# The sample token's query-times-state product computed by VectorE from a turned copy of the state, in place of eight TensorE products

## The chip, the cores and the metric

The kernel runs on the 8 cores of one Trainium2 chip, one program on all of them with different data. The metric is device microseconds of the slowest core. TensorE (PE) does the matmuls, VectorE (DVE) and ScalarE (ACT) the elementwise work, GpSimd (POOL) a little of it, and SyncE (SP) issues most DMA transfers. Each engine works through its own list of instructions in order, and engines wait for each other on semaphores.

## The reference, cut to what matters

One layer of a decoder with two token mixers. For the 2048 prompt tokens and for one sample token per core, the normalised input is multiplied by `w_in`; from the parts come q, k, v, gates and the inputs of a short convolution. Three output products follow (`pc`, `pm`, `out`), and a last normalisation. For a sample token the matrix memory does one step, with `C` of 4 heads x 256 values x 128 keys:

```python
s = jnp.einsum('bhtd,bhsd->bhts', qc, kc) * Dm
num = w_int[..., None] * jnp.einsum('bhvd,bhtd->bhtv', C, qc) + jnp.einsum('bhts,bhsv->bhtv', s, vc)
den = w_int * jnp.einsum('bhd,bhtd->bht', n, qc) + jnp.sum(s, axis=-1)
h = num / jnp.maximum(jnp.abs(den), jnp.exp(-m_t))[..., None]
C_new = f_end[..., None, None] * C + jnp.einsum('bhs,bhsv,bhsd->bhvd', w_end, vc, kc)
```

With one token, `num` is also `C_new` times q; that is how the kernel before takes it. The kernel after takes it as written here: the old `C` times q, scaled by the forget factor, plus v times the input factor times k.q. Both write `C_new` out.

## The kernel before

The work is a list of 132 jobs, `JOBS`, numbered j. A job has a 512 KB block of weights or tokens. SP loads it into one of four buffers `operand_raw` (`load`, L274), ACT writes its rounded high part `operand_hi` (`hi`, L393), DVE its low part `operand_lo` (`lo`, L588), and PE multiplies: for most jobs 8 x 3 products of 128x258 into one PSUM bank (`product`, L978). ACT and DVE work three jobs ahead of PE on the two parts. `load(j)` waits until the low part of job j-4 is written. The loops of all engines run over the same j; at the top of iteration j, ACT does `hi(j+3)` and DVE `lo(j+3)`, then each does `side(j)` (the work beside the products) and then `evacuate(j)`, which reads the job's bank. Jobs 0 to 13 are token tiles, 14 to 31 q, k and gates, 32 to 45 the outer products of the prefix, 46 to 53 v (`V0` = 46), then gates and convolution up to 107, and 108 to 131 the three output products.

The banks of the later jobs are 0, 1, 2 in turn. So job 94 writes the bank that job 91 wrote, and PE waits before it for `bank_read0`, which the evacuation of job 91 raises. Job 91 is the last `b` row of the convolution: DVE evacuates it (L647, `conv<-conv,bank`), waits for its own result, and then raises the semaphore. Jobs 92 to 107 are gates (`gm`, `gc`), evacuated by ACT alone (L443).

The sample token's state is handled by `decode(at)`, called from `side` at `DECODE_AT`: stages 0, 1, 2, 3 and 4 at jobs 91, 94, 97, 99 and 101. In stage 0, DVE makes new n and n times q and multiplies `C_sample` (`CD`, keys on the 128 partitions, 1024 values along the row) by the forget factor (L796). In stage 1, PE sums n.q over the partitions (L1085) and DVE adds v times k to the state (L803, four operations) and makes the reciprocal of the denominator. In stage 2, PE multiplies the state by q, eight products of one column (L1090), and DVE scales the result. Stages 3 and 4 normalise it and multiply it into the gate `GA`. DVE code of an iteration stands between `lo(j+3)` and `evacuate(j)`:

```python
lo(j + AHEAD)
...
side(j)        # decode(DECODE_AT[j]) is the last but a few lines of it
evacuate(j)
```

`link(ins)` makes DVE wait for its own instruction before the next one. `KWT` and `ACC` (`k_weighted_tile`, `k_weighted_sum`) are used by the outer products only, and by the normaliser sum (`n_mm`, in PE's `side(47)`). The order of all engines is written out by hand; nothing is scheduled by a tool.

Of the kernel before, what the change touches and what calls it, by code (L numbers as in the profile page):

```python
# [23 lines left out]
F32 = mybir.dt.float32  # L24
# [5 lines left out]
P = 128  # L30
# [105 lines left out]
        self.eng.wait_ge(self.sem, self.n)  # L136


def build(nc, blocks, first_parts, tiles_t, tiles_r, x_own, small_in, state_c, y_out, ys_out, c_out, m_out, conv_out, cs_out, ns_out, ms_out, v_row, max_rows):
    top, first = ExitStack(), ExitStack()  # L140
    with top:
        sem = lambda name: top.enter_context(nc.semaphore(name))

        def sb(name, shape, dt=F32, ctx=top):
            return ctx.enter_context(nc.sbuf_tensor(name, shape, dt))
# [13 lines left out]
        HALF = sb("minus_half", [P, NPRE])  # L159
        EPSC = sb("epsilon", [P, 1])  # L160
        IF = sb("gates", [P, NTILE, 2 * NH])
        GW = sb("gate_w", [P, KB, 4 * NH], F32R)
        ssx = sb("sumsq_tokens", [P, NPRE])
        rst = sb("rstd_tokens", [P, NPRE])
# [70 lines left out]
        cu_done, num_done, den_set, h_set, sq_set, c_set = (  # L235
            sem(n) for n in ("cu_done", "num_done", "den_set", "h_set", "sq_set", "c_set"))
        var_set, rs_set, hn_set, ht_done, hg_set = (sem(n) for n in ("var_set", "rs_set", "hn_set", "ht_done", "hg_set"))
        v_packed, v_out, v_in = sem("v_packed"), sem("v_row_out"), sem("v_row_in")
        max_out, max_in, sums_read = sem("max_rows_out"), sem("max_rows_in"), sem("sums_read")
        dec_set, dec_mm, dec_var, dec_rs, hg_hi, hg_lo = (  # L240
# [29 lines left out]
        with nc.Block() as block:  # L270

            @block.sync
            def _(sp):
                def load(j):  # L274
                    kind, i = JOBS[j]
                    if j >= NR:
                        sp.wait_ge(lo_set, j - NR + 1)
                    if kind == "tile":
                        src = tiles_t[i]
                    elif kind == "outer":  # L280
                        src = tiles_r[i]
                    else:
                        src = blocks[BLOCKS.index((kind, i))]
                    sp.dma_start(RAW[:, j % NR, :], src).then_inc(raw_in[j % NR], 16)

                for part, (k0, k1) in enumerate(PARTS):
                    at, nk = P * k0 * FIRST_ROW, k1 - k0
                    split, end = at + P * nk * KIF, at + P * nk * FIRST_ROW
                    sp.dma_start(WKR[:, k0:k1, :], first_parts[:, at:split].rearrange("o (p k n) -> p (o k) n", p=P, k=nk)).then_inc(wk_in[part], 16)  # L289
                    sp.dma_start(XF[:, k0:k1], first_parts[:, split:end].rearrange("o (p k t n) -> p (o k) t n", p=P, k=nk, t=FIRST_TILES)).then_inc(first_in[part], 16)  # L290
                sp.dma_start(SM[:, KB:], small_in[:, KB:]).then_inc(const_in, 16)
                load(FIRST_TILES)
                sp.dma_start(QK[:, :, :], x_own).then_inc(xo_in, 16)
                for j in range(4, NJ):
                    if j == V0:
                        sp.wait_ge(used, C0)
                        sp.dma_start(CD[:, :, :], state_c).then_inc(cd_in, 16)
                    if j == OUT0 - 4:
                        sp.wait_ge(dec_mm, 2)
                        sp.wait_ge(qw_set, NOWN)  # L300
                        sp.dma_start(QK[:, :, :], x_own).then_inc(xr_in, 16)
                    if j == MAX_OUT:
                        sp.wait_ge(max_set, 1)
                        sp.dma_start(max_rows, cM[HP:HC, :]).then_inc(max_out, 16)
                    if j == MAX_IN:
                        sp.wait_ge(max_out, 16)
                        sp.dma_start(QW[:, :, :, :].rearrange("p c h t -> p (c h t)"), max_rows.rearrange("(o r) t -> o (r t)", o=1).partition_broadcast(P)).then_inc(max_in, 16)
                    if j == E0 + 6:
                        sp.wait_ge(v_packed, 1)
                        sp.dma_start(v_row.rearrange("o (p k) -> p (o k)", k=KB), smk[:, 2, :]).then_inc(v_out, 16)  # L310
                    load(j)
                sp.wait_ge(c_set, NOWN * NH)
                sp.dma_start(c_out, CS[:, :, :]).then_inc(out_done, 16)
                sp.dma_start(m_out, row[0:1, 2, HC:HC + NH]).then_inc(out_done, 16)
                sp.wait_ge(cv_set, KB)
                sp.dma_start(conv_out, UT[:, :, :]).then_inc(out_done, 16)
                sp.wait_ge(dec_set, 2)
# [256 lines left out]
            def _(dve):  # L574
# [212 lines left out]
                def decode(at):  # L787

                    q, k = QT[:, :, SAMPLE], KT[:, :, SAMPLE]
                    if at == 0:  # L790
                        nc.vector.tensor_tensor(sm[:, 7, :], k, sm[:, 6, :], ALU.mult)
                        link(nc.vector.tensor_tensor(sm[:, 8, :], small("n"), sm[:, 5, :], ALU.mult))
                        link(nc.vector.tensor_tensor(sm[:, 8, :], sm[:, 8, :], sm[:, 7, :], ALU.add))
                        nc.vector.tensor_tensor(sm[:, 9, :], sm[:, 8, :], q, ALU.mult).then_inc(dec_set, 1)
                        dve.wait_ge(cd_in, 16)
                        link(nc.vector.tensor_tensor(CD[:, :, :], CD[:, :, :], bc(sm[:, 5, :], DHV), ALU.mult))  # L796
                    elif at == 1:
                        dve.wait_ge(dec_mm, 1)
                        dve.wait_ge(v_in, 16)
# [2 lines left out]
                        for h in range(NH):  # L802
                            last = nc.vector.scalar_tensor_tensor(out=cd_blocks[:, h, :, :], in0=v_all[:, h, :, :],  # L803
                                                                  scalar=sm[:, 7, h:h + 1], in1=cd_blocks[:, h, :, :], op0=ALU.mult, op1=ALU.add)
                        link(nc.vector.tensor_copy(sm[:, 10, :], BK[5][:, 0:NH]))
                        last = nc.vector.scalar_tensor_tensor(out=sm[:, 9, :], in0=sm[:, 10, :], scalar=-1.0, in1=sm[:, 4, :],
                                                              op0=ALU.mult, op1=ALU.max)
                        last.then_inc(dec_set, 1)
                        dve.wait_ge(dec_set, 2)
                        link(nc.vector.tensor_tensor(sm[:, 9, :], sm[:, 9, :], sm[:, 10, :], ALU.max))  # L810
                        link(nc.vector.reciprocal(sm[:, 11, :], sm[:, 9, :]))
                    elif at == 2:
                        dve.wait_ge(dec_mm, 2)
                        n3 = smk[:, 0, :].rearrange("p (h a) -> p h a", a=2)
                        link(nc.vector.tensor_tensor(n3, BK[5][:, 0:KB].rearrange("p (h a) -> p h a", a=2), bc(sm[:, 11, :], 2), ALU.mult))
                        nc.vector.tensor_tensor(smk[:, 1, :], smk[:, 0, :], smk[:, 0, :], ALU.mult).then_inc(dec_set, 1)
                    elif at == 3:
                        dve.wait_ge(dec_mm, 3)
                        link(nc.vector.tensor_reduce(sm[:, 9, :], BK[5][:, 0:KB].rearrange("p (h a) -> p h a", a=2), AX.X, ALU.add))
                        nc.vector.tensor_scalar(sm[:, 10, :], sm[:, 9, :], 1.0 / DHV, EPS, ALU.mult, ALU.add).then_inc(dec_var, 1)  # L820
                    elif at == 4:
# [12 lines left out]
                def side(j):  # L834
# [20 lines left out]
                    if j == V0 + 1:  # L855
                        dve.wait_ge(n_mm, 1)
                        nc.vector.tensor_copy(CS[:, :, DHV], BK[3][:, 0:NH]).then_inc(n_set, 1)
                    if j in VT_AT:
                        c = VT_AT.index(j)
                        dve.wait_ge(vt_mm, c + 1)  # L860
# [70 lines left out]
            def _(pe):  # L931
# [150 lines left out]
                def decode(at):  # L1082
                    if at == 1:
                        pe.wait_ge(dec_set, 1)
                        nc.tensor.matmul(BK[5][:, 0:NH], ones[:, :], sm[:, 9, :], start=True, stop=True).then_inc(dec_mm, 1)  # L1085
                    elif at == 2:
                        pe.wait_ge(dec_set, 2)
                        for k in range(KB):
                            h, a = k // 2, k % 2
                            last = nc.tensor.matmul(BK[5][:, k:k + 1], CD[:, h, a * P:(a + 1) * P], QT[:, h, SAMPLE:SAMPLE + 1], start=True, stop=True)  # L1090
                        last.then_inc(dec_mm, 1)
                    elif at == 3:
                        pe.wait_ge(dec_set, 3)
                        nc.tensor.matmul(BK[5][:, 0:KB], ones[:, :], smk[:, 1, :], start=True, stop=True).then_inc(dec_mm, 1)
# [95 lines left out]
def program():  # L1190
# [5 lines left out]
    def out(name, *shape):  # L1196
# [5 lines left out]
          out("y_out", NOWN, P, D), out("ys_out", P, KB), out("c_out", P, NH, DHV + 1), out("m_out", 1, NH), out("conv_out", P, KB, 4),  # L1202
          out("cs_out", P, NH, DHV), out("ns_out", P, NH), out("ms_out", 1, NH),
          nc.dram_tensor("v_row", [1, D], F32, kind="Internal").ap(),
          nc.dram_tensor("max_rows", [NOWN * NH, P], F32, kind="Internal").ap())
    return nc


# [55 lines left out]
```

## Time and profile before

| | us |
|---|---|
| median of 3 runs | 515.1 (514.94 to 515.31) |
| the profiled execution, its own time | 517.17 |
| its span, slowest core (core 1) | 515.6 |
| spans of the other cores | 512.1 to 514.3 |
| PE busy | 504.6 (98%) |
| DVE busy | 299.9 (58%) |
| ACT busy | 234.8 (46%) |
| DMA read from HBM | 82.47 MB |

The profile is that of one execution on its slowest core. The profiled execution took 517.17 us, 1.57 us more than the span of its slowest core and 2.07 us more than the median; so differences are added to 517.17 and then brought down by 2.07. "Idle before" in a row is the time the engine stood still ahead of that instruction, with what released it. Matmuls overlap, so a row's time is longer than the distance to the next start. Two records of the trace belong to one f32 product of the source.

### The profile page before, as it was taken

To read this page: it belongs to the slowest core of one execution; us is meant where nothing else is said; L and a number is where in the kernel's file an instruction comes from. 1 tells how busy PE (TensorE), PEld (TensorE's weight loads), DVE (VectorE), ACT (ScalarE), POOL (GpSimd) and SP (SyncE) were. 2 spreads that over 40 slices of the span, in tenths; PEclk is the share of its full clock that TensorE was granted. 3 is DMA by queue.
4 is the path that set the end of the run, shared out by engine and by line. 5 is a ranking of instruction groups with operands and counts; after the bars stand their busy time and mean duration, and the time that the engine had idled before them with its cause. 6 is when DMAs were issued, how large, how long until landed. Compare 5 with 4: busy or idle time off the path is not lost.

```text
span 515.6 us, 10543 instructions; the slowest of 8 cores (512.1 to 515.6 us)
## 1 busy us (share of the span) xinstructions
PE 504.6 (98%) x3831; PEld 486.8 (94%) x3831; DVE 299.9 (58%) x496; ACT 234.8 (46%) x378; POOL 48.9 (9%) x45
## 2 busy tenths in 40 slices
PE   8899999999999999999999999999999999999994
PEld 8899999999998888889999999999999999999994
DVE  3555543355789774351347666876678455658642
ACT  4456575344552323253443555445554446334451
POOL 1160000200045132000000000000000000000031
PEclk9899999999999999999999999999999999999998
DMA  7898664343854243223237554554466555564542
GB/s 194 284 269 290 225 222 163 107 167 97 265 169 139 84 134 112 81 85 118 85 93 243 156 164 139 189 165 130 158 183 214 155 187 171 191 253 164 166 124 83
DMA packets 24694, 85.28 MB, mean 165 GB/s; under 512 B 3388, under 2 KB 4036, under 8 KB 24388
## 3 DMA queue, kind: packets, MB, share of 16 engines
q1 hardware_dynamic: 22196, 76.22, 46.8%
q10 hardware_dynamic: 2304, 7.87, 4.8%
q8 instruction: 32, 0.52, 0.4%
q0 software_dynamic: 144, 0.52, 0.3%
q14 instruction: 18, 0.15, 0.1%
HBM read 82.47 MB, written 2.13 MB: 164 GB/s over the span
## 4 chain that ended last, share of the span: by engine, by line
PE 95%; DMA 2%; DVE 1%; SPq 1%; issue 0%; ACT 0%; POOL 0%; DVEq 0%; ACTq 0%; POOLq 0%
PE bank L978 58%; PE bank L966 15%; PE bank L943 14%; PE bank L990 2%; DMA k_prefix<-first_parts 2%; PE bank L1074 1%; PE bank L1075 1%; PE bank L1073 1%; PE bank L1015 0%; PE bank L1055 0%; PE bank L1079 0%; PE bank L1119 0%; SPq L290 0%; PE bank L1090 0%; SPq L289 0%
## 5 line engine op out<-in xcount | busy, mean ns | idle before, releaser
L588 DVE TENSOR_TENSOR operand_lo<-operand_raw,operand_hi 128x1024 fp32r<-128x1024 f32 x115 | 142.6, 1241 | 110.1 <-ACT operand_hi L393 105.5
L978 PE MATMUL bank<-xn_hi,operand_hi 128*128 128x258 f32 (+1 forms) x640 | 184.0, 287 | 0.0
L978 PE MATMUL bank<-xn_hi,operand_lo 128*128 128x258 f32 (+1 forms) x640 | 181.1, 283 | 0.0
L978 PE MATMUL bank<-xn_lo,operand_hi 128*128 128x258 f32 (+1 forms) x640 | 180.3, 282 | 0.0
L393 ACT ACTIVATE operand_hi<-operand_raw 128x1024 fp32r<-128x1024 f32 x115 | 121.0, 1053 | 42.4 <-PE bank L978 25.4
L978 PEld LDWEIGHTS bank<-xn_hi,operand_hi 128*128 128x128 f32 x640 | 120.6, 188 | 0.7 <-issue 0.2
L978 PEld LDWEIGHTS bank<-xn_lo,operand_hi 128*128 128x128 f32 x640 | 120.7, 189 | 0.3
L978 PEld LDWEIGHTS bank<-xn_hi,operand_lo 128*128 128x128 f32 x640 | 120.4, 188 | 0.0
L943 PE MATMUL bank<-wk_hi,operand_hi 128*128 128x260 f32 x224 | 64.5, 288 | 2.7 <-DVE operand_lo L890 2.7
L943 PE MATMUL bank<-wk_hi,operand_lo 128*128 128x260 f32 x224 | 64.1, 286 | 0.0
L943 PE MATMUL bank<-wk_lo,operand_hi 128*128 128x260 f32 x224 | 64.0, 286 | 0.0
L978 PE MATMUL bank<-z_hi,operand_hi 128*128 128x258 f32 x192 | 54.8, 285 | 0.0
L978 PE MATMUL bank<-z_hi,operand_lo 128*128 128x258 f32 x192 | 54.3, 283 | 0.0
L978 PE MATMUL bank<-z_lo,operand_hi 128*128 128x258 f32 x192 | 54.3, 283 | 0.0
L943 PEld LDWEIGHTS bank<-wk_hi,operand_hi 128*128 128x128 f32 x224 | 42.9, 192 | 3.2 <-issue 3.1
L966 PE MATMUL bank<-kw_hi,operand_lo 128*128 128x512 f32 x112 | 44.2, 395 | 0.0
L966 PE MATMUL bank<-kw_lo,operand_hi 128*128 128x512 f32 x112 | 43.9, 392 | 0.0
L966 PE MATMUL bank<-kw_hi,operand_hi 128*128 128x512 f32 x112 | 43.6, 389 | 0.0
L943 PEld LDWEIGHTS bank<-wk_lo,operand_hi 128*128 128x128 f32 x224 | 43.0, 192 | 0.0
L943 PEld LDWEIGHTS bank<-wk_hi,operand_lo 128*128 128x128 f32 x224 | 42.9, 192 | 0.0
L978 PEld LDWEIGHTS bank<-z_lo,operand_hi 128*128 128x128 f32 x192 | 36.4, 190 | 0.0
L978 PEld LDWEIGHTS bank<-z_hi,operand_hi 128*128 128x128 f32 x192 | 36.3, 189 | 0.0
(248 smaller groups left out, 576.1 us busy)
## 6 DMA issues: line engine op xcount, KB each, us to landing
operand_raw<-blocks SPq DMA_DIRECT2D x104, 512.0 KB, 3.8
token_rows<-tiles_r ACTq DMA_DIRECT2D x14, 512.0 KB, 5.3
operand_raw<-tiles_r SPq DMA_DIRECT2D x14, 512.0 KB, 3.4
operand_raw<-tiles_t SPq DMA_DIRECT2D x11, 512.0 KB, 6.6
q_and_k<-x_own SPq DMA_DIRECT2D x2, 1040.0 KB, 11.6
k_prefix<-first_parts SPq DMA_DIRECT2D x4, 260.0 KB, 5.7
k_prefix<-first_parts SPq DMA_DIRECT2D x2, 520.0 KB, 11.1
operand_raw<-first_parts SPq DMA_DIRECT2D x4, 192.0 KB, 6.4
```

The source lines that it names most:

```text
L393: nc.scalar.activation(WH[:, j % NHL], operand(j), ACT.Copy, scale=scale).then_inc(hi_set, 1)
L588: ins = nc.vector.tensor_tensor(WL[:, j % NHL], operand(j), high, ALU.subtract)
L943: last = nc.tensor.matmul(dst, x[:, s, k, :], w[:, k, c0:c1], start=(k == 0 and m == 0), stop=(k == KB - 1 and m == 2))
L966: last = nc.tensor.matmul(BK[mb][:, :], x[:, s, mb, :], w[:, i % 3, :], start=(i == 0 and m == 0), stop=(i == NPRE - 1 and m == 2))
L978: last = nc.tensor.matmul(row_of(b, n), w[:, s, k, :], x[:, k, c0:c0 + n], start=(k == 0 and m == 0), stop=(k == KB - 1 and m == 2))
L990: last = nc.tensor.matmul(dst.rearrange("p (a n) -> p a n", a=2), z[:, k, h * DQK:(h + 1) * DQK], w[:, s:s + 2, k, :], start=(k == 0 and m ...
L1073: nc.tensor.matmul(BK[6][:, 0:DHV + 1], KW[:, h, :], VA[:, c, h, :], start=True, stop=True).then_inc(cu_done, 1)
L1074: nc.tensor.matmul(BK[5][:, 0:DHV + 1], Dm[:, c, h, :], VA[:, c, h, :], start=True, stop=False)
L1075: nc.tensor.matmul(BK[5][:, 0:DHV + 1], QW[:, c, h, :], CS[:, h, :], start=False, stop=True).then_inc(num_done, 1)
```

## The change

A second copy of the sample token's state, `state_turned`, comes from the host: value channels on the partitions, 8 blocks of 128 keys along the row. It goes into the space of `KWT`. The token's query (`qpack`, 128 x 4) is written to device memory (`q_row`) and read back to every partition into the space of `ACC`, key by key with the four heads next to each other, so that one head's keys are 4 elements (16 bytes) apart. At job 91 DVE multiplies the copy by the query, sums over the keys and scales by the forget factor. PE's n.q sum takes k.q along (`nq_and_kq`), and stage 1 adds the v part. Stage 2 is gone on both engines.

```diff
+        CT = KWT[:, :, :].rearrange("p a (k d) -> p (a k) d", d=DQK)
+        QROW = ACC[:, :].rearrange("p (d h) -> p h d", h=NH)
@@ sync, in the loop over j
                     if j == OUT0 - 4:
-                        sp.wait_ge(dec_mm, 2)
+                        sp.wait_ge(kt_done, NOWN)
+                        sp.wait_ge(dec_set, 1)
                         sp.wait_ge(qw_set, NOWN)
...
+                    if j == V0 + 8:
+                        sp.wait_ge(kwl_set, NPRE)
+                        sp.wait_ge(acc_set, NPRE)
+                        sp.dma_start(CT, state_turned).then_inc(ct_in, 16)
+                        sp.wait_ge(q_packed, 1)
+                        sp.dma_start(q_row.rearrange("o (p h) -> p (o h)", h=NH), qpack[:, :]).then_inc(q_out, 16)
+                    if j == V0 + 13:
+                        sp.wait_ge(q_out, 16)
+                        sp.wait_ge(n_mm, 1)
+                        sp.dma_start(ACC[:, :], q_row.partition_broadcast(P)).then_inc(q_in, 16)
@@ vector, decode, at == 0
-                        nc.vector.tensor_tensor(sm[:, 9, :], sm[:, 8, :], q, ALU.mult).then_inc(dec_set, 1)
+                        nc.vector.tensor_tensor(qk2[:, 1, :], k, q, ALU.mult)
+                        nc.vector.tensor_tensor(qk2[:, 0, :], sm[:, 8, :], q, ALU.mult).then_inc(dec_set, 1)
                         dve.wait_ge(cd_in, 16)
                         link(nc.vector.tensor_tensor(CD[:, :, :], CD[:, :, :], bc(sm[:, 5, :], DHV), ALU.mult))
+                        dve.wait_ge(ct_in, 16)
+                        dve.wait_ge(q_in, 16)
+                        c4 = CT.rearrange("p (h a) d -> p h a d", a=2)
+                        link(nc.vector.tensor_tensor(c4, c4, QROW.unsqueeze(2).to_broadcast([P, NH, 2, DQK]), ALU.mult))
+                        link(nc.vector.tensor_reduce(smk[:, 3, :], CT, AX.X, ALU.add))
+                        n3 = smk[:, 0, :].rearrange("p (h a) -> p h a", a=2)
+                        link(nc.vector.tensor_tensor(n3, smk[:, 3, :].rearrange("p (h a) -> p h a", a=2), bc(sm[:, 5, :], 2), ALU.mult))
                     elif at == 1:
...
                         link(nc.vector.tensor_copy(sm[:, 10, :], BK[5][:, 0:NH]))
+                        v3 = smk[:, 3, :].rearrange("p (h a) -> p h a", a=2)
+                        link(nc.vector.tensor_tensor(sm[:, 9, :], sm[:, 6, :], BK[5][:, NH:2 * NH], ALU.mult))
+                        link(nc.vector.tensor_tensor(v3, smk[:, 2, :].rearrange("p (h a) -> p h a", a=2), bc(sm[:, 9, :], 2), ALU.mult))
+                        link(nc.vector.tensor_tensor(smk[:, 0, :], smk[:, 0, :], smk[:, 3, :], ALU.add))
...
-                    elif at == 2:
-                        dve.wait_ge(dec_mm, 2)
                         n3 = smk[:, 0, :].rearrange("p (h a) -> p h a", a=2)
-                        link(nc.vector.tensor_tensor(n3, BK[5][:, 0:KB].rearrange("p (h a) -> p h a", a=2), bc(sm[:, 11, :], 2), ALU.mult))
+                        link(nc.vector.tensor_tensor(n3, n3, bc(sm[:, 11, :], 2), ALU.mult))
                         nc.vector.tensor_tensor(smk[:, 1, :], smk[:, 0, :], smk[:, 0, :], ALU.mult).then_inc(dec_set, 1)
@@ vector, side
                         nc.vector.tensor_copy(CS[:, :, DHV], BK[3][:, 0:NH]).then_inc(n_set, 1)
+                        nc.vector.tensor_copy(qpack[:, :], QT[:, :, SAMPLE]).then_inc(q_packed, 1)
@@ tensor, decode
-                        nc.tensor.matmul(BK[5][:, 0:NH], ones[:, :], sm[:, 9, :], start=True, stop=True).then_inc(dec_mm, 1)
-                    elif at == 2:
-                        pe.wait_ge(dec_set, 2)
-                        for k in range(KB):
-                            h, a = k // 2, k % 2
-                            last = nc.tensor.matmul(BK[5][:, k:k + 1], CD[:, h, a * P:(a + 1) * P], QT[:, h, SAMPLE:SAMPLE + 1], start=True, stop=True)
-                        last.then_inc(dec_mm, 1)
+                        nc.tensor.matmul(BK[5][:, 0:2 * NH], ones[:, :], qk2[:, :, :].rearrange("p a h -> p (a h)"), start=True, stop=True).then_inc(dec_mm, 1)
```

TensorE between job 96 (bank 2) and job 97 (bank 0), before:

```order
L978 MATMUL bank2<-xn_lo,operand_hi 128x258
L978 MATMUL bank2<-xn_hi,operand_lo 128x258
L1090 MATMUL bank5<-q_and_k,C_sample 128x1 [waits dec_set]
L1090 MATMUL bank5<-q_and_k,C_sample 128x1 x7
L978 MATMUL bank0<-xn_hi,operand_hi 128x258 [waits lo_set,bank_read0]
```

and after:

```order
L1004 MATMUL bank2<-xn_hi,operand_hi 128x258
L1004 MATMUL bank2<-xn_lo,operand_hi 128x258
L1004 MATMUL bank2<-xn_hi,operand_lo 128x258
L1004 MATMUL bank0<-xn_hi,operand_hi 128x258 [waits lo_set,bank_read0]
L1004 MATMUL bank0<-xn_lo,operand_hi 128x258
```

The eight products of the state are gone from between the two jobs. TensorE between job 93 (bank 2) and job 94 (bank 0), after the change:

```order
L1004 MATMUL bank2<-xn_lo,operand_hi 128x258
L1004 MATMUL bank2<-xn_hi,operand_lo 128x258
L1111 MATMUL bank5<-nq_and_kq,ones 128x8 [waits dec_set]
L1004 MATMUL bank0<-xn_hi,operand_hi 128x258 [waits lo_set,bank_read0]
L1004 MATMUL bank0<-xn_lo,operand_hi 128x258
```

The sum product is 8 columns instead of 4, and the first product of job 94 waits for `bank_read0` as before.

VectorE in iteration 91, from the low part of job 94 to that of job 95, before:

```order
L588 TENSOR_TENSOR operand_lo<-operand_raw,operand_hi 128x1024 [waits dve_own,hi_set]
L791 TENSOR_TENSOR sample_small<-q_and_k,sample_small 128x4
L792 TENSOR_TENSOR sample_small<-small,sample_small 128x4
L793 TENSOR_TENSOR sample_small<-sample_small 128x4 [waits dve_own]
L794 TENSOR_TENSOR sample_small<-sample_small,q_and_k 128x4 [waits dve_own]
L796 TENSOR_TENSOR C_sample<-C_sample,sample_small 128x1024 [waits cd_in]
L647 TENSOR_TENSOR conv<-conv,bank 128x258 [waits dve_own,used]
L588 TENSOR_TENSOR operand_lo<-operand_raw,operand_hi 128x1024 [waits cv_set,hi_set]
```

and after:

```order
L603 TENSOR_TENSOR operand_lo<-operand_raw,operand_hi 128x1024 [waits dve_own,hi_set]
L806 TENSOR_TENSOR sample_small<-q_and_k,sample_small 128x4
L807 TENSOR_TENSOR sample_small<-small,sample_small 128x4
L808 TENSOR_TENSOR sample_small<-sample_small 128x4 [waits dve_own]
L809 TENSOR_TENSOR nq_and_kq<-q_and_k 128x4 [waits dve_own]
L810 TENSOR_TENSOR nq_and_kq<-sample_small,q_and_k 128x4
L812 TENSOR_TENSOR C_sample<-C_sample,sample_small 128x1024 [waits cd_in]
L816 TENSOR_TENSOR k_weighted_tile<-k_weighted_tile,k_weighted_sum 128x1024 [waits dve_own,state_turned_in,q_row_in]
L817 TENSOR_REDUCE sample_blocks<-k_weighted_tile 128x8 [waits dve_own]
L819 TENSOR_TENSOR sample_blocks<-sample_blocks,sample_small 128x8 [waits dve_own]
L662 TENSOR_TENSOR conv<-conv,bank 128x258 [waits dve_own,used]
L603 TENSOR_TENSOR operand_lo<-operand_raw,operand_hi 128x1024 [waits cv_set,hi_set]
```

Four operations, two of them over 1024 elements, now stand ahead of the evacuation of job 91 (L647, after L662).

## Rows read from the trace of the kernel before

**Rows 1.** Head of the page: span, busy time of each engine.

```profile
span 515.6 us, 10543 instructions; the slowest of 8 cores (512.1 to 515.6 us)
PE 504.6 (98%) x3831; PEld 486.8 (94%) x3831; DVE 299.9 (58%) x496; ACT 234.8 (46%) x378; POOL 48.9 (9%) x45
```

**Rows 2.** Waits of PE, whole span: us in total, times, longest us.

```profile
PE bank L943 <- DVE operand_lo L890: 2.7, 2, 2.3
PE bank L1130 <- POOL ones L331: 1.4, 1, 1.4
PE bank L1005 <- ACT vT L420: 0.4, 1, 0.4
```

**Rows 3.** Timeline of PE at jobs 93, 94, 96: start us, us, engine, line.

```profile
393.62 0.29 PE L978 MATMUL bank<-xn_hi,operand_lo 128*128 128x258 f32 x1
393.88 0.37 PE L978 MATMUL bank<-xn_hi,operand_hi 128*128 128x258 f32 x1
...
402.58 1.84 PE L1090 MATMUL bank<-q_and_k,C_sample 128*128 128x1 f32 x16
```

**Rows 4.** Timeline of ACT: evacuations of jobs 96, 97, 98, and its waits.

```profile
274.03 1.06 ACT L393 ACTIVATE operand_hi<-operand_raw 128x1024 fp32r<-128x1024 f32 x1 [1.60 <-DMA operand_raw<-blocks]
...
391.38 0.42 ACT L528 ACTIVATE z_hi<-conv 128x258 fp32r<-128x258 f32 x1 [2.05 <-DVE conv L647]
...
402.84 0.39 ACT L443 ACTIVATE gate_m<-bank 128x258 f32<-128x258 f32 x1 [1.53 <-PE bank L978]
...
407.50 0.39 ACT L443 ACTIVATE gate_c<-bank 128x258 f32<-128x258 f32 x1 [3.33 <-PE bank L978]
...
410.37 0.39 ACT L443 ACTIVATE gate_m<-bank 128x258 f32<-128x258 f32 x1 [1.54 <-PE bank L978]
```

**Rows 5.** Timeline of DVE, iterations 91 to 95.

```profile
389.08 0.17 DVE L793 TENSOR_TENSOR sample_small<-sample_small 128x4 f32<-128x4 f32 x1
389.36 0.17 DVE L794 TENSOR_TENSOR sample_small<-sample_small,q_and_k 128x4 f32<-128x4 f32 x1
389.46 1.23 DVE L796 TENSOR_TENSOR C_sample<-C_sample,sample_small 128x1024 f32<-128x1024 f32 x1
390.86 0.42 DVE L647 TENSOR_TENSOR conv<-conv,bank 128x258 f32<-128x258 f32 x1 [0.17 <-DVE C_sample L796]
391.55 1.23 DVE L588 TENSOR_TENSOR operand_lo<-operand_raw,operand_hi 128x1024 fp32r<-128x1024 f32 x1 [0.27 <-DVE conv L647]
...
396.58 2.62 DVE L803 SCALAR_TENSOR_TENSOR C_sample<-h,sample_small,C_sample 128x256 f32<-128x256 f32 x4
...
400.46 2.36 DVE L588 TENSOR_TENSOR operand_lo<-operand_raw,operand_hi 128x1024 fp32r<-128x1024 f32 x2 [0.17 <-DVE sample_small L811]
```

**Rows 6.** Groups of DVE instructions by line and form: busy us, mean ns of one.

```profile
L668 DVE SCALAR_TENSOR_TENSOR conv<-u_row,conv_w_half,conv 128x256 f32<-128x256 f32 x8 | 3.9, 482 | 4.3 <-ACT conv L456 4.3
L803 DVE SCALAR_TENSOR_TENSOR C_sample<-h,sample_small,C_sample 128x256 f32<-128x256 f32 x4 | 2.6, 714 | 0.0
L796 DVE TENSOR_TENSOR C_sample<-C_sample,sample_small 128x1024 f32<-128x1024 f32 x1 | 1.2, 1225 | 0.0
```

**Rows 7.** Stretches of core 1: busy us (x) by engine, granted clock, DMA share, GB/s.

```profile
18.00:20.00 2.00, 1.11 (x5) 1.14 (x6) 2.00 (x4) 2.00 (x4) 0.00 (x0) 0.75 1.03 328
20.00:22.00 2.00, 2.00 (x11) 2.00 (x11) 1.63 (x8) 0.18 (x2) 0.00 (x0) 0.50 0.73 295
22.00:24.00 2.00, 2.00 (x17) 2.00 (x17) 1.17 (x3) 0.90 (x1) 0.00 (x0) 0.89 0.34 105
24.00:26.00 2.00, 2.00 (x19) 2.00 (x18) 0.22 (x1) 0.00 (x0) 1.57 (x1) 1.00 1.25 311
```

**Rows 8.** Waits of PE on core 7, the longest early one there.

```profile
PE bank L943 <- DVE operand_lo L890: 1.7, 2, 1.1
```

**Rows 9.** The same stretches on core 7, around its 1.1 us wait.

```profile
14.00:18.00 4.00, 2.94 (x25) 2.77 (x24) 2.39 (x3) 2.33 (x5) 0.00 (x0) 1.00 0.99 305
18.00:22.00 4.00, 4.00 (x36) 4.00 (x35) 3.29 (x11) 2.53 (x4) 0.00 (x0) 1.00 1.03 284
```

**Rows 10.** DMA issues: engine, count, KB each, median us to landing.

```profile
C_sample<-state_c SPq DMA_DIRECT2D x1, 512.0 KB, 4.3
h<-v_row POOLq DMA_DIRECT2D x1, 512.0 KB, 7.5
```

More of the change, by code:

```diff
@@ L136, in link, with build @@
         self.eng.wait_ge(self.sem, self.n)
-def build(nc, blocks, first_parts, tiles_t, tiles_r, x_own, small_in, state_c, y_out, ys_out, c_out, m_out, conv_out, cs_out, ns_out, ms_out, v_row, max_rows):
+def build(nc, blocks, first_parts, tiles_t, tiles_r, x_own, small_in, state_c, y_out, ys_out, c_out, m_out, conv_out, cs_out, ns_out, ms_out, v_row, max_rows, state_turned, q_row):
     top, first = ExitStack(), ExitStack()
@@ L161, in build @@
         IF = sb("gates", [P, NTILE, 2 * NH])
+        CT = KWT[:, :, :].rearrange("p a (k d) -> p (a k) d", d=DQK)
+        QROW = ACC[:, :].rearrange("p (d h) -> p h d", h=NH)
+        qpack, qk2 = sb("q_sample", [P, NH]), sb("nq_and_kq", [P, 2, NH])
         GW = sb("gate_w", [P, KB, 4 * NH], F32R)
@@ L237, in build @@
         var_set, rs_set, hn_set, ht_done, hg_set = (sem(n) for n in ("var_set", "rs_set", "hn_set", "ht_done", "hg_set"))
+        q_packed, q_out, q_in, ct_in = sem("q_packed"), sem("q_row_out"), sem("q_row_in"), sem("state_turned_in")
         v_packed, v_out, v_in = sem("v_packed"), sem("v_row_out"), sem("v_row_in")
@@ L811, in decode @@
                         link(nc.vector.reciprocal(sm[:, 11, :], sm[:, 9, :]))
-                    elif at == 2:
-                        dve.wait_ge(dec_mm, 2)
                         n3 = smk[:, 0, :].rearrange("p (h a) -> p h a", a=2)
-                        link(nc.vector.tensor_tensor(n3, BK[5][:, 0:KB].rearrange("p (h a) -> p h a", a=2), bc(sm[:, 11, :], 2), ALU.mult))
+                        link(nc.vector.tensor_tensor(n3, n3, bc(sm[:, 11, :], 2), ALU.mult))
                         nc.vector.tensor_tensor(smk[:, 1, :], smk[:, 0, :], smk[:, 0, :], ALU.mult).then_inc(dec_set, 1)
                     elif at == 3:
-                        dve.wait_ge(dec_mm, 3)
+                        dve.wait_ge(dec_mm, 2)
                         link(nc.vector.tensor_reduce(sm[:, 9, :], BK[5][:, 0:KB].rearrange("p (h a) -> p h a", a=2), AX.X, ALU.add))
@@ L1204, in program @@
           nc.dram_tensor("v_row", [1, D], F32, kind="Internal").ap(),
-          nc.dram_tensor("max_rows", [NOWN * NH, P], F32, kind="Internal").ap())
+          nc.dram_tensor("max_rows", [NOWN * NH, P], F32, kind="Internal").ap(),
+          inp("state_turned", P, KB, DQK), nc.dram_tensor("q_row", [1, NH * DQK], F32, kind="Internal").ap())
     return nc
@@ L1249 @@
             small_in=np.ascontiguousarray(np.concatenate([parts[n] for n in SMALL], 1), dtype=np.float32),
-            state_c=np.ascontiguousarray(a["state_mlstm_C"][0, c].transpose(2, 0, 1))))
+            state_c=np.ascontiguousarray(a["state_mlstm_C"][0, c].transpose(2, 0, 1)),
+            state_turned=np.ascontiguousarray(a["state_mlstm_C"][0, c].reshape(KB, P, DQK).transpose(1, 0, 2))))
     res = run_bass_kernel_spmd(program(), maps, core_ids=list(range(NCORES))).results
```

## The prediction

> **What bounds the kernel now.** I read the head of the page first: PE is busy 504.6 of 515.6 us, DVE 58% and ACT 46% [rows 1]. Then the waits of PE: three entries, 4.5 us together [rows 2]. The first two belong to the warm-up and the first token tiles, the 0.4 us to the sums at the very end. In between nothing holds PE up. So a microsecond taken out of PE's list is a microsecond of the kernel, as long as PE still finds its operands and its banks ready. And work given to DVE is free only up to the slack that DVE has at that very place. The whole question is therefore read in 20 us of trace, from job 91 to job 98, and not from the 58%.
>
> Three views show this stretch. The timeline of PE gives the distance of starts at the place of the removed products. The timeline of ACT gives a second measure of the same thing, as it evacuates each gate bank the moment PE is done. The timeline of DVE shows how late DVE already is with the bank of job 91.
>
> **What is removed.** ACT evacuates jobs 96, 97 and 98 at 402.84, 407.50 and 410.37 us [rows 4]. A plain job takes 410.37 - 407.50 = 2.87 us; the one with the eight sample products ahead of it takes 4.66 us. The products cost 4.66 - 2.87 = **1.79 us** of PE, and their own row says the same (1.84 us busy, overlapping its neighbours [rows 3]). Stage 2 on DVE was two tiny operations with slack around them; it moves into stage 1. [...] Gain: -1.79 us, all of it on the path.
>
> **What is added at job 91.** DVE runs these ahead of L647, which empties bank 0 for job 94.
> - k times q, 4 elements, no wait behind it: L794 to L796 is 0.10 us [rows 5].
> - The multiply of 128x1024 with its wait for itself. L796 has the same form: 1.225 us, and 1.40 us from its start to the next [rows 5, 6]. But its second operand is the forget factor, while the new one reads the query 16 bytes apart. The trace has one large operation with a spread operand: L803 reads `h` 32 bytes apart and takes 714 ns where L668, same kind and same 256 elements, takes 482 [rows 6]. That is 0.91 ns more per element. At 1024 elements: +0.93 us. So the multiply costs between 1.40 us (16 bytes cost nothing) and 2.33 us (16 bytes cost what 32 do), start to start.
> - The sum over keys, 1024 elements read, 8 written. No reduce of this size is in the trace. Bounds: 0.9 us (a one-operand pass somewhat quicker than L796) and 1.6 us; I take L796's 1.40, since it reads as many elements.
> - The scaling by the forget factor, a waited-for tiny operation: L793 to L794 is 0.28 us [rows 5].
>
> Together: 0.10 + 1.40 + 1.40 + 0.28 = 3.18 us with a free spread, 4.11 us with a costly one. I take the costly one. Nothing below 32 bytes is measured here, but 16 bytes still put each key of the query apart from the next of its own head, as in L803, and not beside it, as in all other rows.
>
> [...]
>
> **The slack it meets.** Before, L647 starts at 390.86; it takes 0.42 us, DVE waits for it, and the next operation begins at 391.55 [rows 5]. With 0.06 us for PE to see it (ACT's L528 began 0.10 us after L647's end [rows 4, 5]), PE could have begun job 94 at about 391.6. It began at 393.88 [rows 3]. The slack is **2.27 us**. This is thin because DVE comes late to this point: the waiting ACT L528 stood 2.05 us for it [rows 4].
>
> So PE stands at job 94 for 3.18 - 2.27 = 0.91 us, or 4.11 - 2.27 = **1.84 us**. This new wait takes the place of the removed products: -1.79 + 0.91 = -0.88, or -1.79 + 1.84 = **+0.05 us**.
>
> **What follows behind it.** Does a second wait come? Take the longer case; PE begins jobs 94 to 98 at 395.7, 398.6, 401.5, 404.3 and 407.2. ACT's L528 and the evacuation of job 92 slip to 395.6 and 395.9; then come `hi(96)`, the evacuation of 93 and `hi(97)`, done near 398.3. DVE: `lo(95)` done at 396.9, `lo(96)` 398.5, `lo(97)` 399.6. PE wants them at 398.6, 401.5, 404.3. Then stage 1: 400.46 - 396.58 = 3.88 us before [rows 5], plus four waited-for tiny operations (4 x 0.28) and one of 0.10: 5.1 us, end at 404.7, `lo(98)` 405.9 for a need at 407.2. That leaves 1.3 us: no second wait. SP's loads hang on the same low parts: `load(99)` moves from about 392.8 to 396.9 and lands some 4.3 us later [rows 10], 401.2, when ACT wants it at 401.5. Jobs behind catch up by 3 us each.
>
> **SP and its queue.** At job 54 SP issues the copy (512 KB), waits for `q_packed` and issues the small write; behind it stands `load(54)`. The key sums are long over, and DVE packs the query right behind the n sum in iteration 47, just after the `lo(50)` that `load(54)` waits for anyway: about 0.2 us. At job 59 the broadcast (256 KB) stands ahead of `load(59)`. The nearest rows: 4.3 us for the state, 7.5 us for the 512 KB broadcast from POOL [rows 10]. ACT already waits there once for a block, 1.60 us at 274.03 [rows 4], for `load(60)`, which is held by `v_packed`, not by the queue; PE does not feel it. I put both at 0; if the cover went, the price would be a few us at most and PE would show a wait near jobs 57 to 60. At job 120 SP's wait for `dec_mm` becomes one for earlier events: nothing. The 0.77 MB more beside 82.47 MB I put at nothing, since no wait of PE beyond the first tiles ends on a transfer [rows 2].
>
> **The sum.** Profiled: 517.17 - 1.79 + 1.84 = 517.22 us; less 2.07 us to the median: 515.15, I say **515.2 us**. A measurement of this kernel tells from no change what is over 0.2%, 1.03 us: below 514.1 or above 516.1.
>
> **Rivals.**
> - *A, the spread operand is free:* stall 0.91 us, 514.2 us. For it: the stride is half of that in L803. Against: L803 itself. With a quick reduce (0.5 us less) it is 513.7, which is faster by the measure. 27%.
> - *B, my forecast,* 515.2, own range 514.9 to 515.6. 41%.
> - *C, slower, through TensorE's clock.* On core 1 PE stood 2.3 us early on, and when it resumed the granted clock was at its lower level, 1.2 GHz: 0.50 in the stretch 20 to 22, and back to 1.00 only in that from 24 on [rows 2, 7]. In 20 to 22 there are 11 products where 24 to 26 has 19; with 17 in 22 to 24 and 5 in the first 1.1 us, that is about 1.6 us lost. On core 7 a wait of 1.1 us left it at 1.00 [rows 8, 9]. The stall of B, 1.84 us, lies between the two. If on any core it drops the clock, the kernel takes 515.2 + 1.6 = 516.8 us, since the slowest core counts. It decides from a stall somewhere between 1.1 and 2.3 us. The same sign comes if the multiply takes three times as long per element as L796 does: stall 2.9 us, 516.2 without the clock. 17%.
> - *D, no stall to speak of* (both passes under 1.1 us with their waits): the whole 1.79 us is kept, 513.3 us. Against: no pass over 1024 elements in the trace is that short. 8%.
> - *E, a wait elsewhere*, the blocks behind the broadcast at job 59 or `lo(98)`: 515.7 to 517. 7%.
>
> **Chances.** Faster by over 0.2%: D and half of A, 22%. Slower: C and part of E, 20%. Within: 58%. Range: from A with a quick reduce, and a little below, 513.7, to C, 516.8.
>
> **What would show it.** The evacuations of 96 and 97 by ACT 2.87 us apart. A wait of PE at job 94 released by DVE `conv` (the line that was L647), 1.84 us long in B, 0.9 in A, absent in D. The multiply row at about 2.15 us in B, 1.23 in A; the reduce at about 1.2. Clock 1.00 in the stretch behind job 94; 0.5 somewhere in it on one core would be C. No wait of PE near jobs 50 to 60. Wrong would be: a multiply of another length than these two, a slack other than 2.27 us, or a second wait of PE at job 98.

## The result, and the profile after

The kernel after takes **516.98 us** (median of 6, 516.75 to 517.75) against 515.4 before (median of 6, 514.94 to 516.26). The ratio is 1.0033, 95% interval 1.0023 to 1.0043: slower by 1.6 us. The prediction was 515.2, 513.7 to 516.8.

In some sessions below one die of the chip was disturbed, with a lower granted clock; the numbers called "undisturbed cores" are medians over the spans of all cores whose granted clock was above 0.985, beside the same cores of before in the same session.

**The place the prediction was about.** The waits of TensorE, core 0, kernel after:

```profile
PE bank L1150 <- POOL ones L346: 1.4, 1, 1.4
PE bank L1004 <- DVEq L664: 1.3, 1, 1.3
PE bank L992 <- DVE kw_lo L622: 0.8, 1, 0.8
```

The second is new, 1.3 to 1.4 us on every core; L664 is the semaphore that DVE raises after the evacuation of job 91. The third, ahead of an outer product, is not from the change: five cores of the kernel before show it too, 0.7 to 0.9 us, though core 1 of [rows 2] does not. The timeline of TensorE there, which answers to [rows 3]:

```profile
393.36 0.28 PE L1111 MATMUL bank<-nq_and_kq,ones 128*128 128x8 f32 x2
394.99 0.36 PE L1004 MATMUL bank<-xn_hi,operand_hi 128*128 128x258 f32 x1 [1.35 <-DVEq L664]
```

Start to start this is 1.63 us. Where nothing waits the same step takes 0.14 us (393.74 to 393.88 in the trace before), so the stall is **1.49 us**. The sum product of 8 columns costs no more than that of 4: in f3 below, where nothing waits here, the step from it to the next product is 0.14 us again. VectorE at the same place, which answers to [rows 5]:

```profile
388.65 0.16 DVE L808 TENSOR_TENSOR sample_small<-sample_small 128x4 f32<-128x4 f32 x1
...
389.08 1.22 DVE L812 TENSOR_TENSOR C_sample<-C_sample,sample_small 128x1024 f32<-128x1024 f32 x1
390.53 2.01 DVE L816 TENSOR_TENSOR k_weighted_tile<-k_weighted_tile,k_weighted_sum 128x1024 f32<-128x1024 f32 x1 [0.24 <-DVE C_sample L812]
392.65 1.22 DVE L817 TENSOR_REDUCE sample_blocks<-k_weighted_tile 128x8 f32<-128x1024 f32 x1
393.97 0.17 DVE L819 TENSOR_TENSOR sample_blocks<-sample_blocks,sample_small 128x8 f32<-128x8 f32 x1
394.31 0.42 DVE L662 TENSOR_TENSOR conv<-conv,bank 128x258 f32<-128x258 f32 x1 [0.17 <-DVE sample_blocks L819]
```

The new multiply takes 2.01 us where L812, of the same shape, takes 1.22. From L808 to the evacuation it is 5.66 us; before, from L793 to L647, 1.78 us: 3.88 us were added.

ScalarE's evacuations of jobs 96 and 97, which answer to [rows 4], are 2.86 us apart and no longer 4.66: the eight products are gone from between them.

```profile
401.09 0.39 ACT L458 ACTIVATE gate_c<-bank 128x258 f32<-128x258 f32 x1 [1.53 <-PE bank L1004]
...
403.95 0.39 ACT L458 ACTIVATE gate_m<-bank 128x258 f32<-128x258 f32 x1 [1.22 <-PE bank L1004]
```

The clock stayed up through the stall, at 1.00 on all eight cores. The stretches of core 0, columns as in [rows 7]; the third number from the end is the granted clock:

```profile
392.00:396.00 4.00, 2.65 (x23) 2.59 (x22) 3.36 (x5) 1.17 (x3) 0.00 (x0) 1.00 0.00 0
396.00:400.00 4.00, 4.00 (x36) 4.00 (x35) 3.64 (x6) 3.04 (x5) 0.00 (x0) 1.00 0.59 138
```

So this place gives -1.79 + 1.49 = -0.30 us. It is not where 1.6 us went.

**Where they went.** I laid the two chains of work beside each other. Columns: start us, length us, engine, line, number of products. Before, core 1: the outer products, a fold, and the 28 jobs behind the last decode step.

```profile
150.45 77.05 PE bank L966 x336
...
234.15 2.77 PE bank L990 x24
...
410.39 80.68 PE bank L978 x672
```

After, core 1:

```profile
146.70 78.33 PE bank L992 x336
...
231.69 2.85 PE bank L1016 x24
...
408.01 80.85 PE bank L1004 x672
```

The same 336 products, with no wait among them, take 78.33 us and not 77.05: 233.1 ns each against 229.3. On all eight cores it is 78.2 to 78.6 against 77.05 to 77.16, about +1.2 us. The four folds (the outer products' sums multiplied by two weight blocks, 24 products each) are 0.08 us longer each, +0.3; the last 672 products 0.2 to 0.4. Sum with the other place: -0.30 + 1.2 + 0.3 + 0.2 to 0.4 = **+1.4 to 1.6 us**, and 1.58 was measured. From the start of the outer products to the end of the last 672, core 1 takes 408.01 + 80.85 - 146.70 = 342.16 us after and 410.39 + 80.68 - 150.45 = 340.62 us before; the medians of the eight cores are 1.6 us apart. None of these products was edited, and on core 1 the outer products end at 225 us, before the first new transfer starts at 228.9. What did change ahead of them is the place of their operands: `q_sample` and `nq_and_kq` (4 and 8 floats per partition) are allocated ahead of `gate_w`, and so ahead of `kw_hi`, `kw_lo`, `z_hi` and `z_lo`. `operand_hi`, `operand_lo` and `xn_hi` lie in front of them. The traces hold no addresses, so how far the tiles behind the two moved is not shown; 64 bytes was my estimate, and the runs below put 64 unused bytes in their place.

### The profile page after: what moved, and what is told of

Read it like the earlier page. It is cut to its first block, busy times and chain, and to the rows that moved or that the text cites. A ratio compares the mean times of both kernels' runs of the same rounds, so it can differ in the third digit from the quotient of the medians.

```text
span 514.9 us, 10534 instructions; the slowest of 8 cores (513.6 to 515.4 us)
## 1 busy us (share of the span) xinstructions
PE 503.1 (98%) x3815; PEld 483.6 (94%) x3815; DVE 303.6 (59%) x504; ACT 235.3 (46%) x378; POOL 47.9 (9%) x45
## 4 chain that ended last, share of the span: by engine, by line
PE 87%; DVE 4%; DMA 3%; issue 2%; ACT 1%; SPq 1%; DVEq 0%; POOL 0%; ACTq 0%; POOLq 0%
PE bank L1004 51%; PE bank L992 15%; PE bank L969 14%; PE bank L1016 2%; DMA operand_raw<-tiles_r 2%; DMA k_prefix<-first_parts 2%; PE bank L1101 1%; PE bank L1100 1%; PE bank L1099 1%; ACT operand_hi L408 1%; DVE operand_lo L603 1%; DVE k_weighted_tile L816 0%; PE bank L1041 0%; DVE kw_lo L622 0%; PE bank L1081 0%
## 5 line engine op out<-in xcount | busy, mean ns | idle before, releaser
L1004 PEld LDWEIGHTS bank<-xn_hi,operand_lo 128*128 128x128 f32 x640 | 120.1, 188 | 0.0
L1004 PEld LDWEIGHTS bank<-z_hi,operand_lo 128*128 128x128 f32 x192 | 36.3, 189 | 0.0
```

Of the source, the lines that this page charges most:

```text
L1004: last = nc.tensor.matmul(row_of(b, n), w[:, s, k, :], x[:, k, c0:c0 + n], start=(k == 0 and m == 0), stop=(k == KB - 1 and m == 2))
```

## The experiments

**Is it the addresses? The shift alone, and the change without the shift.** Both edits were timed in the same session.

```diff
 # e1, on the kernel before
+        pad = sb("pad", [P, 16])
         GW = sb("gate_w", [P, KB, 4 * NH], F32R)
 # e2, on the kernel after
-        qpack, qk2 = sb("q_sample", [P, NH]), sb("nq_and_kq", [P, 2, NH])
 ...
         HB = sb("h", [P, NH, DHV])
+        qpack, qk2 = sb("q_sample", [P, NH]), sb("nq_and_kq", [P, 2, NH])
```

> [...] In the trace after, the 336 outer products took 78.2 to 78.6 us against 77.1 before, each fold 2.85 against 2.77 us, and the last 672 products 80.85 against 80.68, though none of their instructions changed. Theory (addresses): the shift alone does this, so this kernel takes 1.2 + 0.3 + 0.2 = 1.7 us more than before, 0.3% slower, with the same three stretches longer. Rival (the change's DMAs or its VectorE work slow the products through contention): no difference, ratio 1.000, outer products 77.1 us.

> The kernel after, with its two new tiles allocated behind all others, so that every other tile has the address it had before. Theory (addresses): outer products back to 77.1 us, folds to 2.77, and only -1.79 us of products and +1.48 us of stall at job 94 are left: 0.3 us faster than before, ratio 0.9994, and 1.6 to 1.9 us faster than the kernel after. Rival (contention from the change's own work): still 1.003.

Undisturbed cores: e1 515.0 against 513.15 us, +1.85; e2 512.95, -0.2. The outer products took 78.2 to 78.3 us in e1 and 77.05 to 77.16 in e2. The addresses theory holds on both sides, and the rival, contention from the change's own work, falls: e1 has none of that work and pays, e2 has all of it and does not.

**What makes VectorE's multiply long, and what the stall is worth.**

```diff
 # e3, on e2
-        QROW = ACC[:, :].rearrange("p (d h) -> p h d", h=NH)
+        QROW = ACC[:, :].rearrange("p (h d) -> p h d", h=NH)
-                        sp.dma_start(q_row.rearrange("o (p h) -> p (o h)", h=NH), qpack[:, :]).then_inc(q_out, 16)
+                        sp.dma_start(q_row.rearrange("o (h p) -> p (o h)", h=NH), qpack[:, :], allow_slow_non_contiguous=True).then_inc(q_out, 16)
 # e4, on e2: the seven lines from dve.wait_ge(ct_in, 16) on go from decode(0) to
+                    if j == V0 + 4:
 # in side(j) of vector, and in sync
-                    if j == V0 + 13:
+                    if j == V0 + 9:
```

> As e2, with the query written to device memory head by head (512 writes of 4 bytes), so that VectorE reads it next to each other and not 16 bytes apart. Theory (a spread operand costs time): the multiply of 128x1024 takes 1.23 us and not 2.01, the wait of TensorE at job 94 falls from 1.48 to 0.70 us, ratio to before 0.998. Rival (the multiply was slow through its in-place write or through the broadcast over the two blocks of a head): the multiply stays at 2.0 us and the time that of e2.

> As e2, with the multiply, the sum over keys and the scaling moved from iteration 91 to iteration 50 of VectorE, where it stood idle for 6.1 us, and the broadcast of the query issued at job 55 and not 59. Theory (the stall is only VectorE's lateness with bank 0 at job 94): no wait of TensorE at job 94, the whole 1.79 us of the removed products is kept, ratio 0.9965, 513.6 us if before is 515.4. Rival (a wait elsewhere takes its place, for a block behind the earlier broadcast, or the low part of job 98 behind the longer stage 1): a wait of TensorE near jobs 50 to 60 or at 98, and less than half of the gain.

In e3 the multiply is as short as expected and the wait at job 94 falls from 1.4 us in e2 to 0.6. Core 3, the multiply's row (ns three times: least, median, most) and the waits of TensorE:

```profile
L816 DVE TENSOR_TENSOR k_weighted_tile<-k_weighted_tile,k_weighted_sum x1: 1226/1226/1226, 395.7 to 395.7; 128x1024 f32<-128x1024 f32 x1
```

```profile
PE bank L1004 <- issue: 5.0, 1, 5.0
...
PE bank L1004 <- DVEq L664: 0.6, 1, 0.6
```

But the kernel is slower, 518.4 against 513.15 us on undisturbed cores. The expectation had not counted the 512 writes of 4 bytes. The transfers of that stretch, 225 to 270 us, on core 3 (KB each, median us to landing):

```profile
operand_raw<-blocks SPq DMA_DIRECT2D x7, 512.0 KB, 19.8
...
q_row<-q_sample SPq DMA_DIRECT2D x1, 2.0 KB, 10.6
```

In the kernel after, the same 2 KB in 16-byte pieces land in 2.2 us. Here they take 10.6, the seven blocks issued in that stretch have a median of 19.8 against 5.9 on core 3 of the kernel after, and TensorE stands 1.0 to 5.0 us in job 53 on cores 0 to 3. On core 3:

```profile
257.39 0.38 PE L1004 MATMUL bank<-xn_hi,operand_lo 128*128 128x258 f32 x1 [5.03 <-issue]
```

The row lies in the middle of the job's products, behind the first, which is the one that waits for the operands, and "issue" means that the profile names nothing TensorE waited for. It does not read as a wait for a late block; that the 4-byte writes bring it follows from the edit, but what held TensorE is not shown. The 16 bytes between the keys do cost 0.78 us of VectorE, 2.01 us at a stride of 4 floats against 1.23 us at a stride of one, and the layout that spares them costs the kernel 5.3 us.

In e4 no wait of TensorE is left at job 94, and none has come near jobs 50 to 60 or at 98: 511.55 against 513.15 us, -1.6 on undisturbed cores.

**Timed again in another session, and all tiles shifted together.**

```diff
 # f4, on the kernel before
+        pad = sb("pad", [P, 16])
         XNH, XNL = sb("xn_hi", [P, KB, NX], F32R), sb("xn_lo", [P, KB, NX], F32R)
```

> The kernel before with 64 unused bytes between gates and gate_w, timed again. Its trace already showed the outer products at 78.2 to 78.3 us instead of 77.1. Theory (addresses): 1.5 to 1.7 us over before, ratio 1.003. Rival (the longer stretches are made up for elsewhere, and the change's slowdown is its own): 1.000 to 1.001.

> The kernel after with its two tiles behind all others, timed again. Theory: -1.79 us for the products, +1.48 for the stall: 0.9994 of before (0.998 to 1.001), 1.5 us under the kernel after. Rival (the shift is not what cost the time): 1.003.

> As f2, with VectorE's pass over the state in iteration 50, timed again. Its trace showed no wait of TensorE between job 3 and the end. Theory: all of the 1.79 us kept, 0.9965 of before. Rival (the end is set elsewhere): 0.999.

> The kernel before with 64 unused bytes ahead of all tiles, so that weights and moving operands shift together. Theory 1 (what counts is where the two operands of a product lie to each other): outer products 77.1 us, time of before. Theory 2 (what counts is the moving operand's own address, a multiple of 128 bytes after the shift): outer products 78.3 us, ratio 1.003, as in f1.

| kernel | ratio to before | undisturbed cores, us from before |
|---|---|---|
| f1, before with 64 bytes behind `gates` | 1.0044 (1.0028 to 1.0061) | +2.1 |
| f2, after, its tiles last | no interval (one execution, 517.13 us) | -0.1 |
| f3, f2 with the pass in iteration 50 | 0.9972 (0.9962 to 0.9983) | -1.6 |
| f4, before with 64 bytes ahead of all | 1.0000 (0.9991 to 1.0009) | +0.1 |

f1 has the cost of the change without the change, and about 0.5 us more than expected, as the stretches themselves are longer: its outer products take 78.2 to 78.6 us, 78.63 on four cores, and its last 672 products 81.09 us on every core, where the kernel after has 80.85 on five and 81.09 on three. f4 has the 64 bytes ahead of `kw_hi` as f1 does, but ahead of its weights too, and costs nothing (outer products 77.11 to 77.16 us), so it is not an address by itself that counts, but where tiles lie to each other. f3 beats the kernel before, **514.34 us** against 515.85 in its session. VectorE's pass now stands in a gap that was idle; the rows of core 1, and the waits of TensorE there:

```profile
248.95 2.03 DVE L881 TENSOR_TENSOR k_weighted_tile<-k_weighted_tile,k_weighted_sum 128x1024 f32<-128x1024 f32 x1 [1.24 <-DMA k_weighted_sum<-q_row]
251.09 1.22 DVE L882 TENSOR_REDUCE sample_blocks<-k_weighted_tile 128x8 f32<-128x1024 f32 x1
252.41 0.17 DVE L884 TENSOR_TENSOR sample_blocks<-sample_blocks,sample_small 128x8 f32<-128x8 f32 x1
253.77 2.45 DVE L603 TENSOR_TENSOR operand_lo<-operand_raw,operand_hi 128x1024 fp32r<-128x1024 f32 x2 [1.19 <-ACT operand_hi L408]
```

```profile
PE bank L970 <- DVE operand_lo L917: 1.8, 1, 1.8
PE bank L1151 <- POOL ones L346: 1.4, 1, 1.4
PE bank L1032 <- ACT vT L435: 0.4, 1, 0.4
```

The pass ends 1.2 us before VectorE has other work, and the three waits of TensorE are those of [rows 2]. The gain is 1.4 to 1.6 us, with the expected 1.79 inside the interval. The chain of core 1 shows that all of it is there:

```profile
148.64 77.16 PE bank L993 x336
...
406.93 80.68 PE bank L1005 x672
```

From the start of the outer products to the end of the last 672 it is 338.97 us; over the eight cores 338.8 to 339.0 against 340.6 to 340.8 before, medians 1.77 us apart. By the same measure f2 takes 340.4 to 340.5 us, 0.24 less than before, where -0.30 was expected, and f1 takes 2.2 us more. What a whole execution adds to this is mainly its start: before that stretch lie 147.0 to 150.5 us on the cores of before, 146.8 to 149.8 in f2. That is why f2 can't be told from before by its times.

**Which tiles, and how large a step.**

```diff
 # g2 and g3, on the kernel before, in place of the 16 floats of f1
+        pad = sb("pad", [P, 32])     # g2; g3 has 8
 # g4, on the kernel before, just ahead of kw_hi
+        pad = sb("pad", [P, 16], F32, first)
```

> The kernel after with its two tiles behind all others, timed once more beside before. Theory: products -1.79, stall +1.48, addresses 0: ratio 0.9994, interval reaching 1. Rival (something in the change costs more that no trace names): 1.001 or over.

> The kernel before with 128 unused bytes between gates and gate_w, twice the shift of f1. Theory 1 (the place of the two operands repeats every 128 bytes): outer products 77.1 us, folds 2.77, ratio 1.000. Theory 2 (any shift between them costs, or it repeats in larger steps): 78.2 or more.

> As g2 with 32 unused bytes. If only the half of a 128 byte step counts, outer products stay at 77.1 us; if it is finer, they are longer, up to 78.3 or beyond.

> The kernel before with the 64 unused bytes just ahead of kw_hi, so that of what the outer products read only kw_hi and kw_lo move, and z_hi, z_lo, which folds and the last products read, stay. Theory (the moving operand's place to the weights): outer products 78.3 us, folds 2.77, last 672 products 80.68, ratio 1.0023. Rival (one of the other shifted tiles, read or written by another engine at the time, disturbs): 77.1 us.

Undisturbed cores, before 513.4: g1 513.3, g2 515.5, g3 515.6 (3 executions), g4 514.75. So e2, f2 and g1, the same kernel three times, are 0.1 to 0.2 us below before, less than these times resolve. 128 unused bytes (g2) cost as much as 64 and do not repeat the pattern, and 32 (g3) cost it too: 78.55 to 78.65 us in both. g4 took the effect apart. Core 2, chain of work:

```profile
148.78 78.32 PE bank L967 x336
...
233.75 2.76 PE bank L991 x24
...
410.03 80.68 PE bank L979 x672
```

Only `kw` and a tile behind it were shifted, and only the products that read `kw` became longer. (On cores 0 and 1 of g4 the last row is 82.2 us; there the granted clock was 0.91 between 448 and 468 us.)

**Does it lie between the moving operand and its weights, and when does it repeat?**

```diff
 # h1, on the kernel before
+        pad = sb("pad", [P, 16])
         WH, WL = sb("operand_hi", [P, NHL, KB, P], F32R), sb("operand_lo", [P, NHL, KB, P], F32R)
 # h2, h3, h4: pad of 64, 256, 1024 floats between gates and gate_w
```

> The kernel before with 64 unused bytes between operand_raw and operand_hi: the weights operand_hi and operand_lo shift by 64, and kw_hi, kw_lo, z_hi and z_lo with them; xn_hi, xn_lo and operand_raw stay. Theory (what counts is where the moving operand of a product lies to its weights): outer products 77.1 us, folds 2.77, last 672 products 80.68. Rival (what counts is where kw and z lie to the tiles that stay in front, or their own address with the front pad's zero a chance): outer products 78.2 or more.

> The kernel before with 256 unused bytes between gates and gate_w. Shifts of 32, 64 and 128 bytes all gave 78.2 to 78.65 us in the outer products. If the pattern repeats every 256 bytes: 77.1 us. If in larger steps: 78.2 or more.

> The same with 1024 bytes: 77.1 us if it repeats in 512 or 1024, else 78.2 or more.

> The same with 4096 bytes: kw_hi and z_hi lie at the same place modulo 4096 to operand_hi before, and both were quick, so a repeat in 4096 or a divisor gives 77.1 us here; 78.2 or more if it does not repeat up to there.

h1, core 0 (its jobs on `xn` first as 120 products between two chunks, core 1):

```profile
147.26 77.16 PE bank L967 x336
...
231.06 2.79 PE bank L991 x24
...
408.03 80.82 PE bank L979 x672
```

```profile
308.88 14.48 PE bank L979 x120
```

The outer products are back at 77.16 us, though `kw_hi` lies where it lay in f1; what was restored is its distance to `operand_hi`. And now products that read `xn_hi`, whose distance to the weights did change, are longer: 14.48 us for 120, against 14.37 in the trace before. The last products, some of which read `xn`, came back in part (80.82). The folds do not fit so well. Their moving operand is made of two weight blocks and their weights are `z`, so their distance is that of before, 2.77 us; but the first takes 2.79 and the other three 2.74, on all eight cores. So the distance alone does not fix a fold to 0.03 us. No run moved `operand_hi` and `operand_lo` alone: the tiles between them and `kw` moved with them in h1, and that these do not matter rests on the products on `xn`.

h2, h3 and h4 all have 77.05 to 77.16, 2.76 to 2.77 and 80.68: the cost is gone at 256, 1024 and 4096 bytes. h2, core 0:

```profile
148.47 77.16 PE bank L967 x336
```

The four are single executions, 517.3, 515.54, 516.19 and 515.78 us beside 515.91, so here the chains carry the verdict and not the times.

| unused bytes between the weights and kw, z | 0 | 32 | 64 | 128 | 256 | 1024 | 4096 |
|---|---|---|---|---|---|---|---|
| 336 outer products, us, least | 77.05 | 78.56 | 78.22 | 78.55 | 77.05 | 77.05 | 77.14 |
| most | 77.16 | 78.65 | 78.63 | 78.64 | 77.16 | 77.16 | 77.16 |

## Why the prediction was wrong, point by point

- **What bounds the kernel, and what is removed: right.** The jobs 96 and 97 are evacuated 2.86 us apart, and where no stall takes their place (f3) the stretch is 1.77 us shorter, where 1.79 was forecast.
- **The multiply: right in kind, 0.21 us too long.** A spread second operand costs nearly as much at 16 bytes as at 32, 0.77 (kernel after against e3) against 0.91 ns per element (L803 against L668): 2.01 us, 2.12 from start to start with its wait, where 2.33 was taken. e3 shows that it is the spread (1.226 us without).
- **The reduce and the small ones: near.** 1.32 us from start to start (1.40 taken), the scaling 0.34 (0.28). All together 3.88 us, 4.11 were summed.
- **The slack: near.** 3.88 - 1.49 = 2.39 us, 2.27 was read. The 0.06 us for TensorE to see the semaphore was an estimate: in the kernel after, on core 1, it began at 393.28, VectorE's next operation at 393.29, and on all eight cores it began 0.25 to 0.26 us after the end of L662.
- **The stall: right in mechanism, too large.** 1.49 us for 1.84. TensorE waits for exactly the semaphore named, on every core. This place gives -0.30 us where +0.05 was summed.
- **What follows behind it, and SP's queue: right.** No second wait; the write of the query lands in 2.2 us and its broadcast in 5.6. In e3, with the same bytes in pieces of 4, the write takes 10.6 us to land and TensorE stands for up to 5 us.
- **The clock, rival C: its mechanism did not occur.** The clock stayed at 1.00 through a stall of 1.49 us. Behind longer stalls it was lower: in e3, behind 4.0 and 5.0 us on cores 2 and 3, it was at 0.50 to 0.51 before it came back, and behind 1.0 and 1.2 us on cores 1 and 0 it stayed at 1.00. The 1.2 GHz of the prediction is what the rate of the products gives: in the stretch at 0.50, on core 1 of the kernel before, products of 260 columns began 0.217 us apart, 1.2 columns in a ns, and from 24 us on, at 1.00, 0.120 us apart. That the time came out near C's 516.8 is luck. C's second form was also summed wrong: a multiply of three times 1.225 us gives a stall of 3.4 us and 516.7, not 2.9 and 516.2. It took 1.6 times as long.
- **The sum: this is the step that failed.** "What is added" listed instructions and transfers, and put the two new tiles at nothing without naming them or giving a reason. They cost 1.7 to 1.9 us in products that no edit touches; 64 unused bytes in their place, without the change, cost 1.85 us (e1) and 2.1 us (f1). With that term the sum is 515.4 - 1.79 + 1.49 + 1.7 to 1.9 = 516.8 to 517.0, against 516.98 measured. Against the forecast of +0.05 us the change brought +1.58; the other 0.3 us between 515.2 and 516.98 is that before measured 515.4 in six runs and 515.1 in the three of the prediction. Nothing in the one trace of before could have shown its size; but the diff showed that tiles read by TensorE would move, and the range left no room for it. The time lies 0.2 us above it.

What stays open: why the distance of the two operands counts, which distances are the best ones (between 0 and 256 unused bytes only 32, 64 and 128 were tried), and whether one is quicker than that of the kernel before. Open too is why cores with the same distance differ (78.22 to 78.63 us with 64 unused bytes), and what held TensorE in e3.

## What to carry to other kernels

When a kernel is bound by TensorE, a new small tile is an edit like any other: put it behind all tiles that TensorE reads (outer products 77.05 to 77.16 us in e2), or fill it up to a size that cost nothing here (256, 1024 and 4096 bytes, each in one trace), before judging what the change itself does. A move of work from a full engine to a half idle one is worth what the idle engine can take at that place; read the slack of the bank or buffer that stands behind it, and if it is under the work's length, put the work into a gap where the same engine stands idle, as far ahead as its data allow. When the time moves and no wait does, compare the lengths of equal stretches of the chain of work between the two kernels, edited or not.

## What the runs showed of the hardware that was not expected

- Products of 512 columns take 229.3 to 229.6 ns each or 232.8 to 234.1 ns, depending on how far their moving operand lies from their weights: slower with 32, 64 or 128 unused bytes put between the two, the same with 256, 1024 and 4096 (f1, g2 to g4, h1 to h4). In the last 672 products, of 258 columns, it is 120.1 or up to 120.7 ns (80.68 and 81.09 us).
- A VectorE multiply with an operand at a stride of 16 bytes takes 2.01 us for 1024 elements (kernel after), and 1.23 us when it is contiguous (e3).
- 2 KB written to device memory as 512 pieces of 4 bytes take 10.6 us to land (e3), as 128 pieces of 16 bytes 2.2 us (kernel after). The 512 KB loads issued in the same stretch have a median of 9.6 to 19.8 us on cores 0 to 3 of e3, and of 4.8 to 5.9 on those of the kernel after.
- TensorE's clock stayed at 1.00 behind stalls of 1.0, 1.2 and 1.49 us (e3, kernel after), and was at 0.50 to 0.51 for a while behind stalls of 2.3, 4.0 and 5.0 us (kernel before, e3).
- A reduce of 1024 elements to 8 takes 1.22 us, as long as a multiply that writes all of them (L817 and L812, kernel after).
